# Two mixers in which preparation, solve masks and modulation sums are issued in another order

### What does this kernel compute?

```python
for l in range(2):
    x = x + 0.5 * swiglu(rms_norm(x, norm_ffn1[l]), ...)         # ffn 0 and 2
    h = rms_norm(x, norm_mix[l])
    proj = h @ w_in[l]                                           # 23 tiles of 128 columns
    p = token_shift(proj[..., :D_SHIFT], shift_mu[l])            # r, k, v and low-rank inputs
    y_rwkv = rwkv7_mixer(p, ...)
    y_attn = attention_mixer(proj[...], ...)
    y_conv = conv_mixer(proj[...], ...)                          # GLU, 31 taps, norm
    x = x + concat(y_rwkv, y_attn, y_conv) @ w_out[l]
    x = x + 0.5 * swiglu(rms_norm(x, norm_ffn2[l]), ...)         # ffn 1 and 3
c_mod = silu(c) @ w_mod + b_mod                                  # used in the second block
cc_mod = silu(c_ctx) @ w_mod + b_mod

# inside rwkv7_mixer
decay = exp(-exp(-softplus(-(w0 + tanh(xw) @ w2)) - 0.5))
a = sigmoid(a0 + xa @ a2);  g = sigmoid(xg) @ g2
kk = k * k_k;  kk = kk * rsqrt(sum(kk * kk, per head) + 1e-12)
k = k * (1 + (a - 1) * k_a)
y = scan(state <- state * decay + (state @ -kk) (kk * a)^T + v k^T;  y = state @ r)
bonus = sum(r * k * r_k, per head) * v
return (group_norm(y) * ln_w + ln_b + bonus) * g
```

### Which lines change?

The preparation is a written-out list `PREP` in place of three spread streams. The first level's masks are written by `first`, among the projection tiles, and the masks of level k+1 by `right(k)` ahead of its own additions; the normed input of a mixer gets its own dense buffer `hL`, and `lev` one that doesn't overlap it. `bonus_in` and `bonus` wait for fewer shifted tiles. The pairs are spread over tiles 15 to 20, with tiles 21 and 22 after them. The modulation sums are issued behind the next norm's sums, and `squares` begins with a Sqrt of one column. The diff, with unchanged context cut:

```diff
@@ -133,9 +133,6 @@
...
 SHIFTED = 10
-PREP_A = [("lora",), ("sgw",)] + [("iclr", j) for j in range(JT)] + [("gate", j) for j in range(JT)]
-PREP_B = [("kk",), ("ksq",)] + [("kln", j) for j in range(JT)] + [("kexp",)] + [("cum", j) for j in range(JT)]
-PREP_C = [("knew",), ("bonus_in",)] + [("bonus", j) for j in range(JT)] + [("decay",), ("pack",)]
 ROW_OF = {0: 0, 1: 1, 2: 2, 3: 3, 6: 4, 7: 5, 8: 6, 9: 7, 10: 8, 11: 9}
@@ -173,8 +170,12 @@
     return [("tile", t) for t in range(a, z)]
-MIX_ORDER = (tiles(0, 2) + spread(tiles(2, 7), PREP_A) + spread(tiles(7, 10), PREP_B) + spread(tiles(10, 14), PREP_C)
-             + spread(tiles(14, TILES), PAIRS) + spread(INVERT, ATTEND, [("taps", k) for k in range(TAPS)]) + [("conv_out",)])
+PREP = [("tile", 0), ("tile", 1), ("tile", 2), ("tile", 3), ("tile", 4), ("lora",), ("sgw",), ("iclr", 0), ("tile", 5), ("iclr", 1), ("iclr", 2),
+        ("kk",), ("ksq",), ("gate", 0), ("tile", 6), ("gate", 1), ("gate", 2), ("tile", 7), ("kln", 0), ("kln", 1), ("kln", 2), ("kexp",),
+        ("cum", 0), ("tile", 8), ("knew",), ("cum", 1), ("cum", 2), ("tile", 9), ("bonus_in",), ("decay",), ("tile", 10), ("pack",), ("tile", 11),
+        ("bonus", 0), ("tile", 12), ("bonus", 1), ("tile", 13), ("bonus", 2)]
+MIX_ORDER = (PREP + tiles(14, 15) + spread(tiles(15, 21), PAIRS) + tiles(21, TILES)
+             + spread(INVERT, ATTEND, [("taps", k) for k in range(TAPS)]) + [("conv_out",)])
 MIX_ORDER += ([("solve", 0), ("center",), ("solve", 1), ("solve", 2), ("carry_in", 0), ("variance",), ("carry_in", 1), ("carry_in", 2),
@@ -327,6 +328,7 @@
...
     keep.put("eps", [P, 5])
+    keep.put("ready", [P, 1])
     for n, k in (("sc", 16), ("mod", 48), ("cmod", 16), ("scale_x", KT), ("scale_c", KT), ("scale_2", KT)):
@@ -409,10 +411,11 @@
...
     over(r.begin["prn"], ("otok", [P, 2, NH * HD]))
-    half = NPROB * P * 4
-    over(hT_at, ("qtr", [P, JT, 2, P]), ("yc", [P, 2, NH * HD]))
-    over(hT_at + half, ("ysq", [P, 2, NH * HD]))
-    over(hT_at + 2 * half, ("mtr", [P, 2, JT, P]))
+    over(hT_at, ("hL", [P, KT, T]))
+    over(hT_at, ("product", [P, NPROB, P]))
+    over(hT_at, ("qtr", [P, JT, 2, P]), ("yc", [P, 2, NH * HD]), ("mtr", [P, 2, JT, P]))
+    over(hT_at + 10 * KT * P, ("lev", [P, NPROB, P]))
+    over(hT_at + 10 * KT * P, ("ysq", [P, 2, NH * HD]))
     r = Region(nc, late_at)
@@ -625,14 +628,15 @@
...
                 norm_sum(6, b.sq9)
-        if f < 2 * DEPTH:
-            te.wait_ge(s.mod_half, MOD_HALVES[f + 1])
-            if f:
-                te.wait_ge(s.mods, f)
-            for n in range(KT):
-                for j in range(2):
-                    m = mm(ps[6][:, 4 * n + 2 * j:4 * n + 2 * j + 2], b.hT[:, n, j * P:(j + 1) * P], ones[:, 0:2])
-            m.then_inc(s.mod, 1)
+
+    def add_mod(f):
+        te.wait_ge(s.mod_half, MOD_HALVES[f + 1])
+        if f:
+            te.wait_ge(s.mods, f)
+        for n in range(KT):
+            for j in range(2):
+                m = mm(ps[6][:, 4 * n + 2 * j:4 * n + 2 * j + 2], b.hT[:, n, j * P:(j + 1) * P], ones[:, 0:2])
+        m.then_inc(s.mod, 1)
     def mixer(l):
@@ -663,12 +667,12 @@
...
                     for k in range(KT):
-                        m = mm(bank[:, ti * T:ti * T + P], b.hT[:, k, ti * P:(ti + 1) * P], w[:, k, :], start=k == 0, stop=k == KT - 1)
+                        m = mm(bank[:, ti * T:ti * T + P], b.hL[:, k, ti * P:(ti + 1) * P], w[:, k, :], start=k == 0, stop=k == KT - 1)
             else:
...
                         te.wait_ge(s.h, KT * (3 * l + 1) + k + 1)
-                    m = mm(bank[:, 0:T], w[:, k, :], b.hT[:, k, 0:T], start=k == 0, stop=k == KT - 1)
+                    m = mm(bank[:, 0:T], w[:, k, :], b.hL[:, k, :], start=k == 0, stop=k == KT - 1)
             m.then_inc(s.pj, 1)
@@ -727,7 +731,7 @@
...
                 p = 4 * i + q
-                m = mm(ps[i][:, q * P:(q + 1) * P], lev(b)[:, p, :], b.yi[:, p, :])
+                m = mm(ps[i][:, q * P:(q + 1) * P], b.lev[:, p, :], b.yi[:, p, :])
             m.then_inc(s.left, 1)
@@ -735,11 +739,11 @@
...
                 p = 4 * i + q
-                m = mm(ps[i][:, q * CH:(q + 1) * CH], b.xi[:, p, :], blocks(product(b)[:, p, :], 1 << k, 1))
+                m = mm(ps[i][:, q * CH:(q + 1) * CH], b.xi[:, p, :], blocks(b.product[:, p, :], 1 << k, 1))
             if k < 5:
...
                     p = 4 * i + q
-                    m = mm(ps[i][:, 4 * CH + q * CH:4 * CH + (q + 1) * CH], product(b)[:, p, :], blocks(b.xi[:, p, :], 1 << k, 0))
+                    m = mm(ps[i][:, 4 * CH + q * CH:4 * CH + (q + 1) * CH], b.product[:, p, :], blocks(b.xi[:, p, :], 1 << k, 0))
             m.then_inc(s.right, 1)
@@ -747,6 +751,7 @@
...
                 te.wait_ge(s.pack, 2 * l + 2)
+                te.wait_ge(s.rkv, SHIFTED * l + SHIFTED)
             t_s = slice(ti * P, (ti + 1) * P)
@@ -955,6 +960,7 @@
...
         norm_sum(7, b.sq8)
+        add_mod(3)
         landed(te, s, u + 1)
@@ -1220,8 +1226,11 @@
...
         norm_sum(3 * l, b.hT[:, :, T:2 * T])
+        if l:
+            add_mod(2 * l - 1)
         ffn(2 * l)
         norm_sum(3 * l + 1, b.hT[:, :, T:2 * T])
+        add_mod(2 * l)
         if l == 0:
@@ -1234,18 +1243,6 @@
     norm_sum(9, b.sq9)
-def flat(b):
-    return b.hT[:, :, :].rearrange("p a b -> p (a b)")
-
-
-def lev(b):
-    return three(flat(b)[:, 0:NPROB * P], NPROB)
-
-
-def product(b):
-    return three(flat(b)[:, NPROB * P:2 * NPROB * P], NPROB)
-
-
 def scalar_program(nc, b, s, xT_in, ctxT_in, w_mod, p_layers, p_wide, p_last, c0_in, cl_in, cs_in, out):
@@ -1262,6 +1259,7 @@
...
             sc.wait_ge(s.norm_sum, n)
+        act(b.ready[:, :], b.eps[:, 0:1], ACT.Sqrt)
         for i in range(4):
@@ -1396,7 +1394,7 @@
...
             sc.wait_ge(s.left, n + 1)
-            act(product(b)[:, 4 * i:4 * i + 4, :], three(ps[i][:, :], 4), ACT.Copy).then_inc(s.left_c, 1)
+            act(b.product[:, 4 * i:4 * i + 4, :], three(ps[i][:, :], 4), ACT.Copy).then_inc(s.left_c, 1)
         def tokens(i):
@@ -1864,13 +1862,14 @@
...
             settle()
-            ve.wait_ge(s.rkv, SHIFTED * l + SHIFTED)
+            ve.wait_ge(s.rkv, SHIFTED * l + 7)
             for j in range(JT):
...
             bank = side("bonus", j)
+            ve.wait_ge(s.rkv, SHIFTED * l + 8 + j)
             tt(b.bonus[:, j, :], v_[:, j, :], bank[:, 0:T], ALU.mult).then_inc(s.bon, 1)
@@ -1893,6 +1892,13 @@
...
         quad = [P, 4, P]
+        def masked(k, i):
+            q = slice(4 * i, 4 * i + 4)
+            if k > 1:
+                ve.wait_ge(s.left, 15 * l + 3 * (k - 2) + i + 1)
+            tt(b.lev[:, q, :], b.lw[:, q, :], wide(level[k], quad), ALU.mult).then_inc(s.left_v, 1)
+
+
         def pair(h):
@@ -1910,20 +1916,14 @@
...
             tt(b.yi[:, q, :], b.yi[:, q, :], wide(ident, quad), ALU.add).then_inc(s.first, 1)
-
-        def left(k, i):
-            n = 15 * l + 3 * (k - 1) + i
-            q = slice(4 * i, 4 * i + 4)
-            if k > 1:
-                ve.wait_ge(s.left, n - 2)
-            else:
-                ve.wait_ge(s.pj, TILES * l + TILES)
-            tt(lev(b)[:, q, :], b.lw[:, q, :], wide(level[k], quad), ALU.mult).then_inc(s.left_v, 1)
+            masked(1, i)
         def right(k, i):
...
             w = 1 << k
+            if k < 5:
+                masked(k + 1, i)
             ve.wait_ge(s.right, n + 1)
@@ -1963,6 +1963,7 @@
...
             ve.wait_ge(s.tok_c, 8 * l + 8)
+            ve.wait_ge(s.pj, TILES * l + TILES)
             ve.memset(b.states[:, :, :, :], 0.0)
@@ -2052,7 +2053,7 @@
...
         steps = {"tile": tile, "lora": lora, "kk": kk, "kexp": kexp, "knew": knew, "bonus_in": bonus_in, "bonus": bonus,
-                 "decay": decay, "pack": pack, "pair": pair, "first": first, "left": left, "right": right, "q_scale": q_scale,
+                 "decay": decay, "pack": pack, "pair": pair, "first": first, "right": right, "q_scale": q_scale,
                  "score": score, "apply": apply, "gains": gains, "center": center, "variance": variance, "normal": normal,
@@ -2293,7 +2294,7 @@
...
         half_residual(2 * l)
-        norm(3 * l + 1, b.hT[:, :, 0:T], b.xT, column(b.pl[l], LP, "norm_mix"))
+        norm(3 * l + 1, b.hL, b.xT, column(b.pl[l], LP, "norm_mix"))
         if l == 0:
```

### What does the profiler show before the change?

One profiled execution on the slowest core, in us unless ns is written; L12 is line 12 of the kernel. 1 busy time (PEld: TensorE's weight loads), 2 busy tenths in 40 slices (PEclk: granted clock), 3 DMA queues, 4 the chain that ended last, 5 costly groups with the idle time before them and its releaser, 6 DMA issues.

```text
span 2258.8 us, 31519 instructions
## 1 busy us (share of the span) xinstructions
PE 2083.9 (92%) x13526; PEld 1842.0 (82%) x13526; DVE 1114.4 (49%) x1992; ACT 725.5 (32%) x1169; POOL 0.2 (0%) x4
## 2 busy tenths in 40 slices
PE   6999897998999999888897999999999899698997
PEld 6999676888999999777786999885556677588996
DVE  5774233337774776324233876404443443327665
ACT  4333213234333433221332443113324022205442
POOL 0000000000000000000000000000000000000000
PEclk9999998999999999899899999988999999799999
DMA  8553222105654765223012774230011222134440
GB/s 320 207 205 140 75 94 75 38 27 225 228 182 150 256 238 196 75 93 112 19 57 112 265 249 178 75 112 19 31 44 57 75 94 94 75 133 166 171 184 20
DMA packets 44955, 291.61 MB, mean 129 GB/s; under 512 B 5136, under 2 KB 6288, under 8 KB 12944
## 3 DMA queue, kind: packets, MB, share of 16 engines
q1 hardware_dynamic: 35280, 256.92, 31.1%
q10 hardware_dynamic: 9536, 32.67, 4.1%
HBM read 288.52 MB, written 1.05 MB: 128 GB/s over the span
## 4 chain that ended last, share of the span: by engine, by line
PE 88%; DVE 6%; ACT 4%; DMA 1%; issue 1%; ACTq 0%; DVEq 0%; SPq 0%
PE ps L583 86%; DVE rstd L1693 1%; PE ps L1022 1%; DMA pl<-in_p_layers 1%; DVE hT L1699 1%; DVE hl L1766 0%; DVE hT L1921 0%; DMA ring<-in_w_last 0%; DVE hT L1701 0%; PE ps L753 0%; ACT wh L1283 0%; DVE hT L1703 0%; ACT L1276 0%; ACT L1428 0%; DVE xdt L2206 0%
## 5 line engine op out<-in xcount | busy, mean ns | idle before, releaser
L583 PE MATMUL ps<-hh,wh 128*128 128x256 f32 x1760 | 506.2, 288 | 26.1 <-DVE hl L1766 25.0
L583 PE MATMUL ps<-hl,wh 128*128 128x256 f32 x1760 | 501.7, 285 | 0.0
L583 PE MATMUL ps<-hh,wl 128*128 128x256 f32 x1760 | 501.6, 285 | 0.0
L583 PE MATMUL ps<-hT,ring 128*128 128x256 f32 (+1 forms) x1408 | 392.6, 432 | 12.8 <-DVE hT L1699 6.1
L583 PEld LDWEIGHTS ps<-hh,wh 128*128 128x128 f32 x1760 | 340.9, 194 | 32.1 <-issue 26.9
L583 PEld LDWEIGHTS ps<-hT,ring 128*128 128x128 f32 x1408 | 274.3, 200 | 107.2 <-issue 64.3
L583 PEld LDWEIGHTS ps<-hl,wh 128*128 128x128 f32 x1760 | 342.0, 194 | 0.0
L583 PEld LDWEIGHTS ps<-hh,wl 128*128 128x128 f32 x1760 | 341.7, 194 | 0.0
L1762 DVE TENSOR_TENSOR wl<-ring,wh 128x1024 fp32r<-128x1024 f32 x220 | 258.9, 1218 | 29.7 <-ACT wh L1283 29.6
L583 PE MATMUL ps<-xh,dh 128*128 128x256 f32 x880 | 249.1, 283 | 0.9 <-DVE xl L1786 0.9
L583 PE MATMUL ps<-xl,dh 128*128 128x256 f32 x880 | 249.0, 283 | 0.0
(11 more groups left out here) (369 smaller groups left out, 2404.1 us busy)
## 6 DMA issues: line engine op xcount, KB each, us to landing
ring<-in_w_layers SPq DMA_DIRECT2D x172, 1024.0 KB, 4.8
ring<-in_w_last SPq DMA_DIRECT2D x73, 1024.0 KB, 4.8
mod_w<-in_w_mod ACTq DMA_DIRECT2D x48, 512.0 KB, 4.0
bias<-in_cl ACTq DMA_DIRECT2D x1, 1152.0 KB, 20.8
cs<-in_cs ACTq DMA_DIRECT2D x1, 1088.0 KB, 8.7
xT<-in_xT ACTq DMA_DIRECT2D x1, 1024.0 KB, 10.2
ctxT<-in_ctxT ACTq DMA_DIRECT2D x1, 1024.0 KB, 10.6
out_x<-hT ACTq DMA_DIRECT2D x1, 1024.0 KB, 4.9
```

The source lines that it names most:

```text
L583: return te.matmul(out, lhsT, rhs, start=start, stop=stop, skip_group_check=group)
```

### How long did it take before?

| | |
|---|---|
| time, median of 3 | 2262.0 us |
| profiled execution: its own time / its span | 2260.65 us / 2258.8 us |
| TensorE busy | 2083.9 us (92%) |
| VectorE busy | 1114.4 us (49%) |
| ScalarE busy | 725.5 us (32%) |
| share of TensorE in the chain of waits that ended last | 88% (VectorE 6%, ScalarE 4%, DMA 1%) |
| first mixer, preparation 245 to 275 us: TensorE busy, granted clock | 26.70 us, 0.89 |
| first mixer, preparation 275 to 312 us | 31.78 us, 0.95 |
| first mixer, pairs 312 to 356 us | 43.69 us, 0.96 |
| first mixer, inversion and attention 356 to 467 us | 96.44 us, 0.91 |
| one projection tile (16 instructions) from 254.33 us on | 3.72 us |
| second mixer | the same sequence of pieces, 710 us later |

### What was predicted before the run?

TensorE was taken to bound the kernel, 2083.9 of 2258.8 us busy. The terms, 2 x (8 + 11) + 6 + 5 = 49 us, a little less for new waits, gave 2216 us, 8 in 10 between 2197 and 2240.

### Did it help?

| | before | after |
|---|---|---|
| median, 4 runs each | 2261.26 us | 2177.76 us |
| lowest to highest | 2259.99 to 2266.02 | 2172.62 to 2179.5 |
| profiled execution: span | 2258.8 us | 2170.8 us |
| TensorE busy | 2083.9 us (92%) | 2046.6 us (94%) |

What follows compares the result with a forecast made beforehand.

Steps and rivals of the forecast that it cites:

- the term for the slow clock: Both mixers: closing gaps also recovers slow clock, some 1.4 us in preparation and 2 us at the solve's start, per mixer.
- the gap ahead of the low-rank product: Preparation: this 4.34 us gap stays, its activations now standing behind tile 4 instead of tile 2, with a Sigmoid between.
- Three gaps of the preparation close: Preparation: waits of the key norm's sum (3.21 us), bonus sum (2.93 us) and first pair (2.29 us) close.
- the clustered key-norm sums: Preparation: three sums together over two banks, the third waiting for a table load and a logarithm; about 1.7 us back.
- One mask level ahead: Solve: left products wait only for their own bank's sums; about 9 us of waits and 2 us slow clock per mixer.
- The clock term: Solve: 2 us of slow clock at the start goes, within the 11 us gain per mixer.
- Slow clock behind the gaps of preparation: Preparation: behind the last gap a tile took 5.16 us against 3.72 at full clock; some 1.4 us may go.
- The norms give 11 us: Norms: modulation sums behind the norm sums give 6 us, the early Sqrt 5 us.
- the order of the sums: Norms: modulation sums behind norm sums fill the root and reciprocal wait; 2 us at each of three norms.
- the early table load: Norms: the early Sqrt hides a 1.28 us table load at about four norms; 5 us.
- The other side: Preparation and solve: late evictions, low clock, delayed masks; 15 us lost per mixer, solve's gain halved, 2265 us; slower 0.02.

### Why the prediction missed: too small a price for the gaps, and one gap too few

The main cause of the measured outcome: in both mixers TensorE's waits for VectorE and ScalarE were closed, 41.7 us of idle time between the two traces, and the same instructions took another 35.0 us less of busy time. Some 28 of these 35.0 us are the low clock around the waits, which went with most of them: the busy time multiplied by one less the granted clock is 32.9 us in the four stretches before and 5.3 us after. Some 4 more come from two heads' pairs standing side by side, 9.0 us in place of 10.9 for the 48 instructions of a mixer. Idle and busy time together, 76.7 us, are 87% of the 88.0 us between the two spans. With the masks alone written late again the kernel took 2203.1 us in place of 2177.8, and the first inversion went from 89.1 to 104.1 us, of which 7.2 us were idle time and 7.9 us busy time of the same products at a clock of 0.92 in place of 1.00. With the preparation alone spread as before it took 2201.8 us, and the inversion behind it stayed at 89.1 us and 1.00: clock is lost next to the gaps.

Two steps of the prediction failed. The larger one is the term for the slow clock, 3.4 us per mixer or 6.8 us in all, where some 28 us came. The other is the gap ahead of the low-rank product, which was to stay at 4.34 us and fell to 1.62 us.

Point by point:

- *Three gaps of the preparation close (3.21, 2.93 and 2.29 us), and the clustered key-norm sums give 1.7 us back.* Right: all three are gone and the new wait is 1.40 us.
- *The gap ahead of the low-rank product, 4.34 us, stays.* Wrong: it fell to 1.62 us. The count of activations between the last tile and the product was right, but it took a Sigmoid placed ahead of the Tanh for one more step, where it spares one table load of 1.28 us and hides the other. With tile 4 moved back behind that product the gap was 4.34 us again and the kernel took 2187.3 us, 9.5 us more. In both mixers the changed kernel's trace has one load of 1.28 us ahead of Sigmoid, Tanh and Sigmoid, that of the kernel with tile 4 moved back has two, one ahead of the Tanh and one ahead of the Sigmoid behind it.
- *One mask level ahead frees 9 us of idle time and 2 us of clock per mixer.* The mechanism was right, the size not. The 3.99 us ahead of the first left product went to zero and the inversion lost 7.2 us of idle time, 11.1 us together. The clock term was off by more: the busy time of the two inversions fell by 8.9 and 10.5 us, 8.5 and 9.6 us of it by the estimate from the granted clock.
- *Slow clock behind the gaps of preparation: 1.4 us per mixer.* This is the term with the largest error together with the one above. Only one slow tile (5.16 us at a granted clock of 0.71 against 3.72 at 1.00) was priced, while the windows of before already showed 0.89, 0.95, 0.96 and 0.91 for the first mixer, and its timeline two more slow tiles, behind the low-rank product (at 0.60) and behind the key norm's first sum (at 0.68):

```profile
247.68 6.11 PE L583 MATMUL ps<-hT,ring 128*128 128x256 f32 x16
...
275.66 5.30 PE L583 MATMUL ps<-hT,ring 128*128 128x256 f32 x16
```

The stretch from the first tile to the first left product lost 6.3 us of busy time in the first mixer and 9.3 us in the second, by the same estimate 3.6 and 5.9 us of it clock. For both mixers 6.8 us of clock were forecast, and some 28 us came.
- Not priced at all was TensorE's busy time apart from the clock. It fell by some 7 us, about 4 of them through the pairs that now stand side by side.
- *The norms give 11 us, six by the order of the sums and five by the early table load.* Around the norms, at the start and in the last stage 11.3 us did go. But with both put back the kernel took 2181.0 us, 3.2 us more than the changed one and within the noise. At the mixers a low clock follows the short sums in either place: put ahead, the norm sums are slow (5.39 us at 0.68 against 3.72 at 1.00); put behind, the mixer's first tiles are (19.19 and 19.42 us at 0.91 and 0.90 against 17.50 at 1.00), where the stretch to the first left product took 109.7 and 108.2 us against 106.3 with them ahead.
- *The other side: crowded VectorE steps hold up evictions and masks.* It didn't happen. The four stretches have no new wait longer than 1.40 us, though VectorE's busy time in them is nearly the same.

What stays open is how the gain divides among the parts. Masks put back cost 25.3 us, preparation 24.0 and norms 3.2; the placing of the pairs alone, tried on the kernel of before, gave 19.5. That is 72.0 of the 83.5 us. The placing closes gaps that the other parts close too, so such a sum depends on the order of the steps, and the clock behind a gap varies: with only the key squares put back, in one execution, the stretch to the first left product kept its busy time in the first mixer and gained 6.9 us in the second. Behind that gap itself four instructions took 1.91 us at a granted clock of 0.50 in both mixers, in place of 1.03 at 1.00. With the masks late three executions took 2202.7 to 2205.1 us and one took 2186.5 us, at a mean granted clock of 0.969 in place of 0.958 to 0.961. So that low clock comes with the gaps is shown for groups of gaps; what a single one costs is not fixed, and what sets it stays open. Open too are some 3 us of busy time that neither the clock nor the pairs explain.

### What carries over to other kernels?

Price a gap of TensorE as its idle time and the clock around it: multiply the busy time of the stretch by one less its granted clock to estimate what the low clock costs there, and expect a good part of it back where all the gaps go (here 28 of 33 us). Operands that don't depend on the chain, such as masks, belong one step ahead in a buffer of their own (here 12.1 us of waits for masks went in the first mixer), and a list in which all engines walk in step deserves one independent tile ahead of every product that waits for a chain on ScalarE or VectorE (here the wait ahead of the first left product fell from 3.99 to 0.78 us with two tiles behind the last pairwise product). Look at the order of the functions on ScalarE when steps are moved: here a Sigmoid first left one load of 1.28 us, and a Tanh first two.

### What did the runs show of the hardware?

- Behind a run of 32 matmul instructions of two columns in 3.6 us, with no gap ahead of them, the granted clock fell: the norm sums took 5.39 us at 0.68 against 3.72 us at 1.00 without them, and, with the short ones placed elsewhere, the next 80 instructions of tiles took 19.19 us at 0.91 against 17.50 at 1.00. It didn't always fall: at another norm, in the kernel before, the sums behind the same 32 instructions took 3.70 us at 1.00.
- The low clock also came with gaps: with the waits for masks put back the granted clock of the first inversion was 0.92 in place of 1.00, and the four instructions behind the key norm's gap took 1.91 us at 0.50 in place of 1.03 us at 1.00.
- The same gap wasn't always followed by the same clock. After 1.62 us of waiting for the low-rank input, the next tile took 5.41 us at 0.68 in the first mixer of the changed kernel and 3.72 us at 1.00 in its second, 6.16 us at 0.60 in the second mixer of the kernel with the squares late, and 3.72 us at 1.00 in its first, which is this row:

```profile
249.63 3.72 PE L586 MATMUL ps<-hL,ring 128*128 128x256 f32 x16
```

- Products over 64 rows of two heads, placed side by side, overlapped: one of each starts at 306.76 us, and 16 of them took 2.97 us, where 8 of one head alone took 1.92 us, both at 1.00.
